# Reordering and merging the RMS-norm gate of a gated-linear-attention core

## The edit

`SPLIT` was 0 and is now a constant 0. In `rms_gate` both squares come first; the second state update of the tile (`upd(1)`, four VectorE operations and a ScalarE copy) is issued after them instead of ahead of `rms_gate`; the f32 copy of the output moves from ScalarE to VectorE and behind the sum of squares; the eight scalings by weight and reciprocal root become one multiplication by the reciprocal root alone. The norm weight is multiplied into `og` instead, by one GpSimd operation a tile, issued after the r projection. The sampled tokens' tile has the same merge, and its square reads PSUM directly.

```diff
                     linear_A(slab, slab_t, xb, xb_t, evac_r, ntl=halfA)
+                    if not SPLIT:
+                        for i_, (t0_, rows_) in enumerate(ttiles):
+                            k.op(pool, lambda e: e.tensor_tensor(out=og[:, :, t0_:t0_ + rows_], in0=og[:, :, t0_:t0_ + rows_],
+                                                                 in1=prm[:, 64:72].unsqueeze(2).broadcast_to([128, NCH, rows_]), op=ALU.mult),
+                                 reads=[c_t], writes=[og_t[c][i_] for c in range(NCH)])
...
-                        def rms_gate(i, t0, rows, pO, pO_t):
+                        def rms_gate(i, t0, rows, pO, pO_t, after=None):
+                            povs = [pO[bk][:, :].rearrange("p (a b) -> p a b", a=4)[:, :, 0:rows] for bk in range(2)]
                             for bk in range(2):
-                                pov = pO[bk][:, :].rearrange("p (a b) -> p a b", a=4)[:, :, 0:rows]
-                                k.op(act, lambda e: e.activation(out=osq[:, bk * 4:bk * 4 + 4, 0:rows], in_=pov, func=AF.Square),
+                                k.op(act, lambda e: e.activation(out=osq[:, bk * 4:bk * 4 + 4, 0:rows], in_=povs[bk], func=AF.Square),
                                      reads=[pO_t[bk]], writes=[osq_t[bk]])
-                                k.op(act, lambda e: e.activation(out=o32[:, bk * 4:bk * 4 + 4, 0:rows], in_=pov, func=AF.Copy),
-                                     reads=[pO_t[bk]], writes=[o32_t[bk]])
+                            if after is not None:
+                                after()
                             pr, pr_t = pb[7], pb_t[7]
                             k.mm([... sum of squares ...], reads=osq_t + [c_t], writes=[pr_t])
+                            for bk in range(2):
+                                k.op(dve, lambda e: e.tensor_copy(out=o32[:, bk * 4:bk * 4 + 4, 0:rows], in_=povs[bk]),
+                                     reads=[pO_t[bk]], writes=[o32_t[bk]])
...
-                            for c in range(NCH):
-                                h = c // 2
-                                k.op(dve, lambda e: e.scalar_tensor_tensor(out=otm[:, c, 0:rows], in0=o32[:, c, 0:rows], scalar=prm_col(64 + c),
-                                                                           in1=rsd[:, h * 128:h * 128 + rows], op0=ALU.mult, op1=ALU.mult),
-                                     reads=[o32_t[c // 4], rsd_t, c_t], writes=[otm_t])
+                            k.op(dve, lambda e: e.tensor_tensor(out=otm[:, :, 0:rows].rearrange("p (h v) i -> p h v i", h=4),
+                                                                in0=o32[:, :, 0:rows].rearrange("p (h v) i -> p h v i", h=4),
+                                                                in1=rsv.unsqueeze(2).broadcast_to([128, 4, 2, rows]), op=ALU.mult),
+                                 reads=o32_t + [rsd_t], writes=[otm_t])
...
-                            upd(1)
                             yield
-                            rms_gate(i, t0, rows, pO, pO_t)
+                            rms_gate(i, t0, rows, pO, pO_t, after=lambda: upd(1))
...
-                            k.op(dve, lambda e: e.tensor_copy(out=o32[:, :, 0:rows], in_=pov), reads=[pO1_t], writes=o32_t)
-                            k.op(act, lambda e: e.activation(out=osq[:, :, 0:rows], in_=o32[:, :, 0:rows], func=AF.Square), reads=o32_t, writes=osq_t)
+                            k.op(act, lambda e: e.activation(out=osq[:, :, 0:rows], in_=pov, func=AF.Square), reads=[pO1_t], writes=osq_t)
...
+                            k.op(dve, lambda e: e.tensor_copy(out=o32[:, :, 0:rows], in_=pov), reads=[pO1_t], writes=o32_t)
```

More of the change, by code:

```diff
@@ L24 @@
 NSLOT = 3
-SPLIT = int(os.environ.get("KSPLIT", "0"))
+SPLIT = 0
 C_ID, C_UP, C_M2P, C_CP, C_US, C_M2S, C_CS, C_SEQ = 0, 128, 256, 384, 512, 640, 768, 896
```

## The computation

```
DEPTH = 2            # layer 0: gated linear attention (GLA), layer 1: gated short convolution, each with an MLP
GLA_HEADS, DK_HEAD, DV_HEAD, CHUNK = 4, 128, 256, 64

def gla_core(q, k, v, g, s0):
    # S_t = diag(exp(g_t)) S_{t-1} + k_t^T v_t ;  o_t = q_t S_t, in chunks of 64
    ...

def gla_mixer(x, s0, w_in, w_gate_up, b_gate, norm_g, w_o):
    ...
    o, s = gla_core(q, k, v, g, s0)
    o = o * rsqrt(mean(square(o), axis=-1) + RMS_EPS) * norm_g
    o = o.reshape(bsz, t, GLA_DV) * silu(r)
    return o @ w_o, s
```

## The kernel as it stood

| what | value |
|---|---|
| time, median of 2 runs | 2543.97 us (2524.07 to 2563.87) |
| profiled execution: its own time | 2494.85 us |
| profiled execution: span of the slowest core (8 cores) | 2493.7 us (2438.2 to 2493.7) |
| TensorE busy | 1928.0 us (77%) |
| VectorE busy | 948.4 us (38%) |
| ScalarE busy | 723.6 us (29%) |
| GpSimd busy | 348.0 us (14%) |
| chain that ended last, by engine | PE 70%, DVE 11%, ACT 7%, issue 7%, DMA 3%, POOL 1% |

### Profiler output for the unedited kernel

One profiled execution on the slowest core, in us unless ns is written; L12 is line 12 of the kernel. 1 busy time (PEld: TensorE's weight loads), 2 busy tenths in 40 slices (PEclk: granted clock), 3 DMA queues, 4 the chain that ended last, 5 costly groups with the idle time before them and its releaser, 6 DMA issues.

```text
span 2493.7 us, 30261 instructions; the slowest of 8 cores (2438.2 to 2493.7 us)
## 1 busy us (share of the span) xinstructions
PE 1928.0 (77%) x9706; PEld 938.1 (38%) x9706; DVE 948.4 (38%) x1635; ACT 723.6 (29%) x1288; POOL 348.0 (14%) x390
## 2 busy tenths in 40 slices
PE   4928987985838987995928987995865869866796
PEld 2413433433423432343423433343435635432353
DVE  1244345351244344333144345333134344434445
ACT  2233134122233143123233144113232141333313
POOL 0012024020011023010012024001001010113001
PEclk7958998995958997785958997786775579987897
DMA  5606977774406975774306887674233647843371
GB/s 110 108 1 102 142 120 110 116 120 101 68 14 99 153 121 88 113 124 101 57 11 102 135 121 116 92 123 105 38 54 116 177 71 119 136 69 55 65 122 39
DMA packets 123647, 239.12 MB, mean 96 GB/s; under 512 B 3859, under 2 KB 20755, under 8 KB 123494
## 3 DMA queue, kind: packets, MB, share of 16 engines
q0 software_dynamic: 100880, 201.37, 52.6%
q1 hardware_dynamic: 22614, 35.82, 4.4%
HBM read 420.83 MB, written 17.70 MB: 176 GB/s over the span
## 4 chain that ended last, share of the span: by engine, by line
PE 70%; DVE 11%; ACT 7%; issue 7%; DMA 3%; POOL 1%; DVEq 0%; SPq 0%; ACTq 0%; POOLq 0%
PE pb L380 47%; PE pb L399 8%; PE pb L592 2%; PE pb L788 2%; DVE ln_tmp L446 2%; DVE S L713 2%; DVE otm L665 2%; PE pb L566 1%; DMA xin<-xp 1%; PE pb L623 1%; PE pb L430 1%; PE pb L575 1%; DVE ln_tmp L444 1%; DVE hq L472 1%; PE pb L558 1%
## 5 line engine op out<-in xcount | busy, mean ns | idle before, releaser
L380 PE MATMUL pb<-xb,ring 128*128 128x512 bf16 (+1 forms) x3392 | 609.1, 342 | 62.3 <-DVE hq L472 28.7
L380 PE MATMUL pb<-hq,ring 128*128 128x512 bf16 (+1 forms) x2560 | 514.8, 362 | 29.2 <-DVE hq L472 27.6
L380 PEld LDWEIGHTS pb<-xb,ring 128*128 128x128 bf16 x3392 | 282.5, 100 | 384.7 <-issue 129.6
L471 ACT ACTIVATE sqt<-pb 128x512 f32<-128x512 f32 (+1 forms) x320 | 160.7, 521 | 710.4 <-PE pb L380 620.7
L380 PEld LDWEIGHTS pb<-hq,ring 128*128 128x128 bf16 x2560 | 223.0, 101 | 317.6 <-issue 152.3
L472 DVE SCALAR_TENSOR_TENSOR hq<-pb,sqt 128x512 bf16<-128x512 f32 (+1 forms) x320 | 183.6, 595 | 347.8 <-ACT sqt L471 347.8
L399 PE MATMUL pb<-xb,ring 128*128 128x512 bf16 x768 | 194.4, 421 | 52.5 <-DVE ln_tmp L446 50.0
L413 DVE TENSOR_TENSOR xf<-xf,pb 128x512 f32<-128x512 f32 x240 | 138.3, 593 | 209.5 <-PE pb L380 209.5
L409 DVE SCALAR_TENSOR_TENSOR xf<-xf,pb 128x512 f32<-128x512 f32 (+1 forms) x160 | 92.2, 593 | 201.0 <-PE pb L380 201.0
L418 ACT ACTIVATE zsq<-xf 128x512 bf16<-128x512 f32 (+1 forms) x160 | 85.3, 552 | 250.4 <-DVE xf L409 165.0
L399 PEld LDWEIGHTS pb<-xb,ring 128*128 128x128 bf16 x768 | 80.4, 106 | 165.6 <-issue 103.0
(11 more groups left out here) (138 smaller groups left out, 1757.3 us busy)
## 6 DMA issues: line engine op xcount, KB each, us to landing
ring<-mlp_w_up POOLq DMA_DIRECT2D x32, 2048.0 KB, 17.0
ring<-mlp_w_down POOLq DMA_DIRECT2D x32, 2048.0 KB, 16.8
ring<-gla_w_in POOLq DMA_DIRECT2D x12, 2048.0 KB, 17.6
ring<-conv_w_in POOLq DMA_DIRECT2D x12, 2048.0 KB, 17.3
xin<-xp SPq DMA_DIRECT2D x16, 512.0 KB, 4.1
ring<-gla_w_o POOLq DMA_DIRECT2D x4, 2048.0 KB, 16.9
ring<-conv_w_out POOLq DMA_DIRECT2D x4, 2048.0 KB, 16.8
yp<-yo SPq DMA_DIRECT2D x16, 512.0 KB, 4.1
```

The costliest lines, as they stand in the source:

```text
L380: fns.append((lambda e, kk_=kk_, ni=ni, n0=n0, nn=nn, m=m: e.matmul(banks[ni][0][:, 0:nn], lhsT=slab[:, kk_, m * 128:(m + 1) * 128], rhs=s ...
L471: k.op(act, lambda e: e.activation(out=sqt[j][:, 0:nn], in_=ps[:, 0:nn], func=AF.Square), reads=[ps_t], writes=[sqt_t[j]])
```

## Timing with the edit

New time over old: 0.9537, so faster.

The changed kernel takes 2426.57 us (median of 12 executions), the kernel before 2496.59 us (median of 10): ratio 0.9537, 95% interval 0.9444 to 0.9629. That is faster. The ratio compares only the fast executions of each kernel, in which neither die ran clearly longer than the other at a lower granted clock (the share of TensorE's full clock that the profile records); the medians are over all executions and lie 70.0 us, 2.8%, apart. The profiled execution of the changed kernel has a span of 2378.5 us on its slowest core, against 2493.7 us before.

A forecast was written before the change was run, and what follows sets the result against it. The prediction took the GLA core as a serial chain with nothing at capacity: about 5 us saved a tile, 80 us over 16, some 3 for the sampled tile, a few for TensorE's restart, giving 2460 us, between 2405 and 2495.

The forecast's parts named there:

- The order: GLA core, each tile: squares ahead of the second state copy, f32 copies on VectorE; Ln starts earlier, saving 2.8 us a tile.
- The merge: GLA core, each tile: eight scalings of 3.54 us become one operation of about 1.2 us, saving 2.3 us a tile.
- The sampled tile: The sampled tokens' tile has the same merged scaling, saving some 3 us more.
- The GpSimd passes: Norm weight on GpSimd: 32 passes of some 8.5 us would fill 272 us against 241, giving about 2575 us; slower: 0.02.
- the base: Kernel time before the change, from which the saving is subtracted to reach 2460 us; the prediction does not state it.
- The few us for a restart of TensorE: TensorE's dense stages, otherwise untouched: a few us taken off for a restart after a shorter pause.

## Afterwards

### Why the prediction was right about the chain and wrong about the time

**The main cause.** The core of the gated linear attention (GLA) is one serial chain of short operations, and the change shortened it: from 15.09 to 9.75 us for the first stage's second tile, from 256.9 to 172.1 us over the 16 tiles of the four stages. With only the eight scalings merged into one and the norm weight moved to GpSimd, 37.3 us of the 256.9 went; with only the squares issued ahead of the second state update and the copies of the output moved to VectorE, 47.8; with both, 84.8. Putting the merged scaling on the chain four more times a tile gave the 84.8 us back (256.9 again). The sampled tokens' tile lost 5.2 us more. That makes 90.0 of the 92 to 93 us by which undisturbed cores became shorter, those with the shortest spans and the highest granted clock (0.83 to 0.84 over the span before, 0.85 after).

**The order, forecast at 2.8 us a tile: right, 2.99.** The squares need only the inter-chunk matmul and no longer stand behind the second state update and its copy. Moving the update alone, with the copies left on ScalarE, gave 37.9 us in 16 tiles; the copies on VectorE gave the other 10. Ln starts when the state copy lets ScalarE go, as forecast: at 141.51 us in that tile, the state copy having begun at 140.55 and taken 1.06.

**The merge, forecast at 2.3 us a tile: right, 2.33.** The scaling of 1,024 elements a partition took 1.226 us, where 1.2 had been estimated from another VectorE operation's 593 ns for 512. The Trainium skill (VectorE: DVE Perf Modes, section "The TRN2 errata — SBUF-src ops pay a fixed extra latency per instruction") states that a VectorE operation on SBUF sources pays a fixed extra cost per instruction, and gives (N+151)/0.96 ns for an fp32 tensor_tensor: by it 691 ns for N = 512 and, as an estimate, 1,224 for N = 1,024. The trace agrees: 1,226 ns, and 691 for the sampled tile's 512 elements.

**The sampled tile, forecast at 3 us: 5.2.** The merge gave 2.8 of it when it was made alone; the square's direct read, ahead of the copy, gave 2.9 when the order was changed alone. The prediction had counted the merge only.

**The GpSimd passes, the prediction's way to a slower kernel: did not come.** It asked for passes of some 8.5 us. A pass with the norm weight took 1.89 us (7.46 for the four of a stage), with its broadcast operand and while VectorE was at work.

**The step that failed: the base.** The prediction added up a saving of about 84 us (80 for 16 tiles, 3 for the sampled tile, a little for TensorE's restart after a shorter pause). Its 2460 us is 84 under 2543.97, the median of two executions; it gives no reason for taking that as the base. The profiled execution of the same kernel, 2494.85 us, stood beside it, and ten executions have a median of 2496.59, 47 us lower. From there the same 84 us lead to 2413. Against 2496.59 the 2460 is a fall of only 1.5%, and the ratio of comparable executions says 4.6%. So the measured median, 2426.57, lies 33 us under the forecast although the chain gained about what was thought: its 80 us came out as 84.8, the sampled tile's 3 as 5.2.

Two executions can be so far off because the slowest core ends the kernel, and it carries stretches of lower clock that come and go. The clocks of those two are not on record. Among later executions of the same kernel, those of 2513 to 2574 us had their slowest core at a granted clock of 0.78 to 0.81, and others at up to 0.84. In the profile before, core 5 fell 21.5 us behind core 1 by 1,082 us (core 1's time), in dense matmuls with the same code, and in a second stretch, by 1,632 us, to 45.4. The window of the first lag, kernel before (window, its length, busy time and count by engine, granted clock, DMA share, GB/s):

```profile
core 1: us, PE busy (x) PEld busy (x) DVE busy (x) ACT busy (x) POOL busy (x), PEclk, DMA share, GB/s
985.00:1085.00 100.00, 96.72 (x431) 41.94 (x430) 39.63 (x58) 19.70 (x34) 6.81 (x9) 0.97 0.84 128
...
core 5: us, PE busy (x) PEld busy (x) DVE busy (x) ACT busy (x) POOL busy (x), PEclk, DMA share, GB/s
985.00:1085.00 100.00, 96.51 (x360) 38.89 (x359) 32.04 (x47) 14.88 (x26) 4.42 (x5) 0.80 0.68 105
```

TensorE is equally busy in both, but core 5 gets through 360 matmuls at a granted clock of 0.80, core 1 through 431 at 0.97. The slowest core of the changed kernel's profile had one such stretch:

```profile
core 1: us, PE busy (x) PEld busy (x) DVE busy (x) ACT busy (x) POOL busy (x), PEclk, DMA share, GB/s
425.00:510.00 85.00, 84.63 (x392) 37.99 (x390) 33.80 (x49) 15.70 (x27) 6.53 (x9) 1.00 0.83 134
...
core 6: us, PE busy (x) PEld busy (x) DVE busy (x) ACT busy (x) POOL busy (x), PEclk, DMA share, GB/s
425.00:510.00 85.00, 82.66 (x302) 33.62 (x309) 30.29 (x45) 12.87 (x22) 3.49 (x4) 0.79 0.73 119
```

So of the 115.2 us between the two profiled slowest cores, 84.7 lie in the four GLA cores, 5.1 in the sampled tile, 4.1 in the output projections, and 21.2 in all the rest, whose code was not touched: there the one core met two slow stretches and the other one. As far as the runs show, these 21.2 us are luck of the executions, and the ratio's 4.6% may hold some of it. With both kernels run again on one chip, the undisturbed cores differ by 92 to 93 us, 92.7 / 2444.9 = 3.8%, inside the interval of the ratio (3.7 to 5.6%). That the change makes such stretches rarer is not shown: on that chip the mean core lay 37.5 us above 2442 before and 35.6 us above 2350 after.

**The few us for a restart of TensorE: open.** The output projections behind the GLA cores took 66.6 us for 69.3 before (median of the cores). Whether the shorter pause did that is not shown: with the chain made as long as before again they took 68.6, but they also vary by some 4 us between cores of one execution.

### What to carry to other kernels

Where a chain of short operations crosses engines, walk it once from one repetition to the next: what does the first waiting operation really need, and what stands ahead of it in its engine's queue only by program order? Issuing the state update behind the squares gave 37.9 us here, moving the copies to another engine 10. Merging small operations on the chain and pushing a constant factor to an idle engine ahead of time gave 37.3, and the two added up. And take a saving off a base whose slowest core had the clock that you expect afterwards, or state it as a share of it; the median of two executions lay 47 us above that of ten.

### What was not expected of the hardware

- The granted clock in dense stretches falls on some cores and not on others of the same die. In the window of 985 to 1,085 us before, cores 4 and 5 had 0.79 and 0.80, cores 6 and 7 of their die 0.97, all with TensorE busy for 96 us or more of the 100. Two of them (columns as in the windows above):

```profile
core 4: us, PE busy (x) PEld busy (x) DVE busy (x) ACT busy (x) POOL busy (x), PEclk, DMA share, GB/s
985.00:1085.00 100.00, 97.24 (x360) 38.92 (x358) 32.72 (x48) 14.23 (x24) 5.29 (x6) 0.79 0.68 105
...
core 6: us, PE busy (x) PEld busy (x) DVE busy (x) ACT busy (x) POOL busy (x), PEclk, DMA share, GB/s
985.00:1085.00 100.00, 97.12 (x428) 42.81 (x438) 41.73 (x62) 21.06 (x35) 8.37 (x12) 0.97 0.86 141
```

  Each such stretch cost about 20 to 24 us. The Trainium skill (TensorE: Matmul & The Clock Gate, section "Seeing it yourself") tells of a limiter that takes a whole die to 13/16 of the clock, 0.81. The size is near, but here two cores of a die had it without the other two, while in the changed kernel's window of 425 to 510 us all four had it (0.79 to 0.80); the measurement decides.
- The same scaling issued again on the same tile costs 1.33 us a pass, start to start, more than its own 1.226.
